# A four-layer backbone on one core: the opening of layer 0 by pairs of feature blocks, and its later modulation weights outside the weight ring

**Profiler page.** How to read it: one execution, slowest core, us unless ns; L and a number is a source line. 1 busy time by engine, 2 the same in 40 slices (tenths; PEclk the granted TensorE clock), 3 DMA queues, 4 the chain that set the end, 5 groups by cost and what they waited for, 6 DMA issues and landing times.

```text
span 2406.9 us, 35733 instructions
## 1 busy us (share of the span) xinstructions
PE 2325.8 (97%) x13820; PEld 1890.7 (79%) x13820; DVE 1734.6 (72%) x2661; ACT 1128.8 (47%) x1948; POOL 336.0 (14%) x269
## 2 busy tenths in 40 slices
PE   6899999999999989999999999899999999989998
PEld 3665888888888559888879877788888889848998
DVE  3476689998476777999875236778999845487875
ACT  3367554333342576434324443455434325286663
POOL 0000311111110004111112003422111102002110
PEclk9999999999999999999999999999999999999999
DMA  8620745556233013555553421044555635404664
GB/s 258 197 80 13 242 137 153 165 160 204 83 103 100 27 63 97 165 158 166 164 179 86 114 70 45 2 132 121 160 167 154 193 116 127 131 10 124 187 181 132
DMA packets 449420, 310.86 MB, mean 129 GB/s; under 512 B 11922, under 2 KB 404802, under 8 KB 448996
## 3 DMA queue, kind: packets, MB, share of 16 engines
q1 hardware_dynamic: 446480, 307.03, 43.1%
q10 hardware_dynamic: 2772, 1.56, 0.2%
HBM read 307.50 MB, written 1.05 MB: 128 GB/s over the span
## 4 chain that ended last, share of the span: by engine, by line
PE 83%; DVE 7%; ACT 4%; DMA 3%; issue 2%; ACTq 0%; SPq 0%; DVEq 0%
PE bank L1690 73%; DMA slab_raw<-in_mod_w 2%; PE bank L1954 2%; PE bank L1974 1%; PE bank L2018 1%; DVE slab_lo L1045 1%; ACT p L791 1%; DVE stat L1316 1%; ACT hb L608 1%; DVE q_part L1375 1%; PE bank L1768 1%; ACT pt L803 1%; ACT slab_hi L593 1%; DVE h_lo L1110 1%; PE bank L1760 0%
## 5 line engine op out<-in xcount | busy, mean ns | idle before, releaser
L1690 PE MATMUL bank<-h_hi,slab_hi 128*128 128x512 f32 (+1 forms) x2416 | 841.1, 348 | 4.5 <-DVE h_lo L1110 2.6
L1690 PE MATMUL bank<-h_lo,slab_hi 128*128 128x512 f32 (+1 forms) x2416 | 828.9, 343 | 0.0
L1690 PE MATMUL bank<-h_hi,slab_lo 128*128 128x512 f32 (+1 forms) x2416 | 828.7, 343 | 0.0
L1045 DVE TENSOR_TENSOR slab_lo<-slab_raw,slab_hi 128x1024 fp32r<-128x1024 f32 (+1 forms) x388 | 526.6, 1358 | 268.1 <-ACT slab_hi L593 266.8
L593 ACT ACTIVATE slab_hi<-slab_raw 128x1024 fp32r<-128x1024 f32 (+1 forms) x388 | 400.8, 1034 | 303.8 <-PE bank L1690 223.6
L1690 PEld LDWEIGHTS bank<-h_hi,slab_hi 128*128 128x128 f32 x2416 | 458.1, 190 | 87.6 <-issue 22.2
L1690 PEld LDWEIGHTS bank<-h_lo,slab_hi 128*128 128x128 f32 x2416 | 458.5, 190 | 53.9 <-issue 1.4
L1690 PEld LDWEIGHTS bank<-h_hi,slab_lo 128*128 128x128 f32 x2416 | 458.2, 190 | 53.8
L1019 ACT ACTIVATE conv<-bank,prm 128x512 f32<-128x512 f32 (+1 forms) x176 | 127.5, 724 | 447.8 <-PE bank L1690 447.8
L1070 DVE SCALAR_TENSOR_TENSOR mod_sum<-slab_raw,cond_wide,mod_sum 128x512 f32<-128x512 f32 x420 | 316.3, 811 | 0.6 <-DMA slab_raw<-in_mod_w 0.6
L1690 PE MATMUL bank<-g_hi,slab_hi 128*128 128x512 f32 (+1 forms) x788 | 272.0, 345 | 0.0
(11 more groups left out here) (246 smaller groups left out, 2660.8 us busy)
## 6 DMA issues: line engine op xcount, KB each, us to landing
slab_raw<-in_ffn_w_up SPq DMA_DIRECT2D x176, 512.0 KB, 3.9
slab_raw<-in_mod_w SPq DMA_DIRECT2D x168, 512.0 KB, 4.6
slab_raw<-in_ffn_w_down SPq DMA_DIRECT2D x64, 512.0 KB, 3.6
slab_gap<-in_mod_w SPq DMA_DIRECT2D x24, 512.0 KB, 8.9
slab_raw<-in_ffn_w_down SPq DMA_DIRECT2D x32, 384.0 KB, 3.2
slab_raw<-in_b_w_qkv SPq DMA_DIRECT2D x24, 512.0 KB, 3.8
slab_raw<-in_c_w_in SPq DMA_DIRECT2D x24, 512.0 KB, 3.8
slab_raw<-in_d_w_qkv SPq DMA_DIRECT2D x24, 512.0 KB, 3.7
```

Source lines behind the costliest of these rows:

```text
L1045: nc.vector.tensor_tensor(wlo[slot][:, 0:w], raw[of][:, 0:w], whi[slot][:, 0:w].bitcast(f32), ALU.subtract).then_inc(s_lo, 1)
L1690: ins = mm(out, l, r, start=first and n == 0, stop=last and n == 2, skip_group_check=parted)
```

**Timings so far.**

| what | us |
|---|---|
| median of 3 runs (lowest, highest) | 2410.19 (2409.68, 2411.97) |
| the profiled execution's own time | 2408.71 |
| its span, from first to last instruction | 2406.9 |
| mean granted TensorE clock of the span | 0.992 of full |

**Computes.**

```python
m_lat = (cond_lat @ mod_w[i] + mod_b[i]).reshape(bsz, N_MOD, 1, dm)
m_ctx = (cond_ctx @ mod_w[i][:, :n_ctx_mod * dm] + mod_b[i][:n_ctx_mod * dm]).reshape(n_ctx_mod, dm)
h_lat = x_lat * (1.0 + m_lat[:, 1]) + m_lat[:, 0]
h_ctx = x_ctx * (1.0 + m_ctx[1]) + m_ctx[0]
...
x_lat = layer_norm(alpha * x_lat + m_lat[:, 2] * y_lat, ln1_g[i], ln1_b[i])
```

**Modification.** The opening goes by pairs of feature blocks. Pair pr (0 to 3) has four slabs of its own: shift and scale for just its 256 features (`open_items`). All 16 slabs of part 0 get places of their own, `open_raw[0..15]`, in memory that the attention uses later; they no longer pass through the ring, and SP issues them without a wait. SP's order becomes, for each pair: its four slabs, its 256 features of the tokens, and for pairs 0 and 1 two dense slabs. Per pair, PE multiplies the four slabs, turns the tokens and the modulation; DVE and ACT make the scale (shift is read from `modT` directly) and modulate. PE puts steps of tiles 0 to 3 between the pairs: tiles 0 and 1 with pairs 0 and 1 as they come, tiles 2 and 3 with both, then all four with pairs 2 and 3. Ahead of pair 2's slabs PE multiplies constants seven times, 256 columns each, into a bank whose content is not used.

The 20 slabs of part 1 leave the ring too. They go into `open_raw[3..10]`, in turn (`late_slot`); SP issues the first eight behind dense slab 5, and then four each ahead of dense slabs 8, 9 and 10, each behind a wait for the slab that its place held before. PE waits for them in groups of four (`late_loads`) and multiplies 6, 2, 3, 3, 3 and 3 after tiles 3 to 8, none after tile 9. In the loop over tiles `split` moves ahead of the square on ACT and ahead of the norm on DVE. The gap slabs share the semaphores `early_loaded`.

```diff
 def mods_after(phase, tile):
     if phase == "qkv":
-        return range(0) if tile % 2 == 0 else range(2 * tile - 2, 2 * tile + 2)
+        return range(*((0,) * 2, (0,) * 2, (0,) * 2, (0, 6), (6, 8), (8, 11), (11, 14), (14, 17), (17, 20), (0, 0))[tile])
     return range(3 * tile, 3 * tile + 3) if tile < 4 else range(0)
+def open_items(pr):
+    return [(pr // 2 + 2 * which, pr % 2, q) for which in range(2) for q in range(2)]
+def late_slot(m):
+    return 3 + m % 8
+def late_loads(m):
+    return m // 4 % PAIRS, 64 * (2 + m // 16)
...
     for m in range(16):
-        order.append(("mod", m))
         mods.append(mod_items(0)[m])
...
-                add_mods(1, mods_after("qkv", ft))
+            mods.extend(mod_items(1))
...
+        open_raw = [place(f"slab_open{s}", [P, SLAB], at=at) for s in range(16)]
...
         def input_bank(k):
-            return bank[k] if k < 6 else bank[k - 4]
+            return bank[4 + k % 2]
...
+            def load_open(pr):
+                for n, item in enumerate(open_items(pr)):
+                    sp.dma_start(open_raw[4 * pr + n][:].rearrange("p (k c) -> p k c", k=4), open_source(*item)
+                                 ).then_inc(early_loaded[pr], 16)
+            for pr in range(PAIRS):
+                load_open(pr)
+                if pr == 0:
                     load_rows(slice(0, 2), s_rows)
-                if place == 8:
-                    load_tokens(slice(0, 2 * P), s_tok)
-                if place == 17:
-                    load_tokens(slice(2 * P, 4 * P), s_tok_2)
-                if place == 18:
-                    load_tokens(slice(4 * P, D), s_tok_3)
-                if place == 20:
+                load_tokens(slice(2 * P * pr, 2 * P * pr + 2 * P), tok_in[pr])
+                if pr < 2:
+                    load(2 * pr)
+                    load(2 * pr + 1)
+            def load_late(ms):
+                for m in ms:
+                    if m < 8:
+                        sp.wait_ge(s_mod_used, late_slot(m) + 1)
+                    else:
+                        sp.wait_ge(s_mod_used, 16 + m - 7)
+                    sp.dma_start(open_raw[late_slot(m)][:].rearrange("p (k c) -> p k c", k=4), mod_source(16 + m)
+                                 ).then_inc(early_loaded[late_loads(m)[0]], 16)
+            for place in range(SLOTS, len(order)):
+                if place == 6:
                     load_rows(slice(2, 8), s_rows_2)
                     c = slice(K_COS, K_EPS)
                     sp.dma_start(cst[:, c], a["k_const"][:, c]).then_inc(s_rope, 16)
+                    load_late(range(0, 8))
+                if 8 <= place <= 10:
+                    load_late(range(4 * place - 24, 4 * place - 20))
...
                 for ft in range(10):
+                    if ft:
+                        split(n + AHEAD)
                     n += 1
...
+                act.wait_ge(s_tok_t, 2 * pr + 1)
+                nc.scalar.activation(xn[:, 2 * pr, :], input_bank(2 * pr)[:], ACT.Copy).then_inc(s_x0, 1)
+                if pr < 2:
...
+                if pr < 2:
+                    split(2 * pr)
+                act.wait_ge(s_x0, pr + 1)
+                act.wait_ge(s_x0_odd, pr + 1)
                 for p in range(2):
                     modulate(0, p, pr)
-            splits_to(AHEAD)
+                if pr < 2:
+                    split(2 * pr + 1)
...
+            def open_row_copy(pr):
+                c = slice(NB // 2 * (pr % 2), NB // 2 * (pr % 2) + NB // 2)
+                dve.wait_ge(s_mod_used, 4 * (pr + 1))
+                if pr >= 2:
+                    dve.wait_ge(s_mod_t, pr - 1)
+                nc.vector.tensor_copy(mod_row[:, c], MOD_ACC[:, c]).then_inc(s_mod_row, 1)
+            def open_evacuate(pr):
+                dve.wait_ge(s_mod_t, pr + 1)
+                dve.wait_ge(s_rows_v, 1)
+                gs, bs = slice(pr // 2, pr // 2 + 3, 2), slice(2 * (pr % 2), 2 * (pr % 2) + 2)
+                of = MOD_T[:, 0:N_MOD * DT * 2].rearrange("p (b g s) -> p g b s", b=4, s=2)
+                to = modT[0][:].rearrange("p (g b) s -> p g b s", b=4)
+                bias_b = prm[:, 0:N_MOD * DT].rearrange("p (g b) -> p g b", b=4)
+                for s in range(2):
+                    ins = nc.vector.tensor_tensor(to[:, gs, bs, s], of[:, gs, bs, s], bias_b[:, gs, bs], ALU.add)
+                ins.then_inc(s_mod_in, 1)
+                dve.wait_ge(s_mod_in, pr + 1)
+                k = slice(2 * pr, 2 * pr + 2)
+                nc.vector.tensor_scalar(coef[0][:, 0:2, k], modT[0][:, DT + 2 * pr:DT + 2 * pr + 2, :].rearrange("p k s -> p s k"),
+                                        1.0, None, ALU.add).then_inc(s_coef, 1)
...
+                if part == 1:
+                    group, filled = late_loads(m)
+                    pe.wait_ge(early_loaded[group], filled)
+                    slab = open_raw[late_slot(m)]
+                else:
+                    slot, filled = raw_slot("mod", n)
+                    pe.wait_ge(loaded[slot], filled)
+                    slab = raw[slot]
...
+                def open_slabs(pr, which):
+                    pe.wait_ge(early_loaded[pr], 64)
+                    if pr >= 2 and which == 0:
+                        pe.wait_ge(s_mod_row, pr - 1)
+                    for q in range(2):
+                        g, h, _ = open_items(pr)[2 * which + q]
+                        for j in range(P // TILE):
+                            z = cond_pad - 2 * g + TILE * (4 * q + j)
+                            ins = mm(MOD_ACC[TILE * j:TILE * j + TILE, NB // 2 * h:NB // 2 * h + NB // 2], cond_wide[:, z:z + TILE],
+                                     open_raw[4 * pr + 2 * which + q][:, NB // 2 * j:NB // 2 * j + NB // 2],
+                                     start=pr == which == q == 0, stop=pr == 3 and which == q == 1, skip_group_check=True)
+                        ins.then_inc(s_mod_used, 1)
...
+                def open_dense(j, *steps):
+                    split_ready(j)
+                    if steps[0] == 0 and j == 2:
+                        pe.wait_ge(s_rows_v, 1)
+                    for pr in steps:
+                        pe.wait_ge(s_hlo, h_steps(0, 1, pr) + 1)
+                        for k in (2 * pr, 2 * pr + 1):
+                            wc = slice(k * P, (k + 1) * P)
+                            ins = three(bank[(fg + j) % 4][:], whi[j][:, wc], wlo[j][:, wc], h_hi[:, k, :], h_lo[:, k, :],
+                                        k == 0, k == DT - 1)
+                    if steps[-1] == PAIRS - 1:
+                        ins.then_inc(s_used, 1)
+                open_slabs(0, 0)
+                pe.wait_ge(s_lam_p, 1)
+                mm(bank[5][:, 0:2], ones[0:HD, :], small[0:HD, 9:11], start=True, stop=True).then_inc(s_lam_d, 1)
+                open_slabs(0, 1)
+                pe.wait_ge(s_rows, 16)
+                turn_rows(2, 0, 2)
+                open_inputs(0)
+                open_turn(0)
+                open_dense(0, 0)
+                open_dense(1, 0)
+                open_slabs(1, 0)
+                open_slabs(1, 1)
+                open_inputs(1)
+                open_turn(1)
+                for _ in range(7):
+                    mm(bank[(fg + 3) % 4][:, 0:LAT], average, cst[:, 0:LAT], start=True, stop=True)
+                open_slabs(2, 0)
+                open_dense(0, 1)
+                open_dense(1, 1)
+                open_slabs(2, 1)
+                open_inputs(2)
+                open_turn(2)
+                open_dense(2, 0, 1)
+                open_slabs(3, 0)
+                open_dense(3, 0, 1)
+                open_slabs(3, 1)
+                open_inputs(3)
+                open_turn(3)
+                for j in range(4):
+                    open_dense(j, 2)
+                pe.wait_ge(s_mod_in, PAIRS)
+                pe.wait_ge(s_rows_2, 16)
+                turn_rows(6, 2, 6)
+                turn_rows(7, 6, 8)
...
+                    if ft < 4:
+                        open_dense(ft, 3)
+                    else:
                         group_free(fg + ft)
-                        project(n, bank[(fg + ft) % 4], h_hi, h_lo, slice(0, T), done=s_used)
-                    n += 1
+                        project(n + ft, bank[(fg + ft) % 4], h_hi, h_lo, slice(0, T), done=s_used)
```

More of the change, by code:

```diff
@@ L321, in build_program @@
         loaded = [sem(f"slab_loaded{s}") for s in range(SLOTS)]
-        gap_loaded = [sem(f"gap_slabs_loaded{s}") for s in range(3)]
+        early_loaded = [sem(f"early_slabs_loaded{s}") for s in range(PAIRS)]
         s_hi, s_lo, s_used = sem("slab_hi_ready"), sem("slab_lo_ready"), sem("slab_used")
@@ L1260, in qkv_norm_rope @@
                     n += 1
+                    if ft:
+                        split(n - 1 + AHEAD)
                     if ft >= 1:
@@ L1738, in mod_slab @@
                 n = mods_before(part) + m
-                slot, filled = raw_slot("mod", n)
-                pe.wait_ge(loaded[slot], filled)
```

(43 more changed lines are left out.)

131 lines of the change are left out of this document (47 added, 84 removed).

**Effect.** Run time went down by 0.79%.

The changed kernel takes 2391.32 us (median of 4 runs, 2390.34 to 2393.02) against 2410.38 for the kernel before (4 runs, 2409.68 to 2411.97): a ratio of 0.9921, 95% interval 0.9904 to 0.9938, 19.1 us less. The forecast was 2394. The profiled execution took 2390.34 against 2408.71. A second set of five runs gave 2392.53 and a ratio of 0.9927 (0.9914 to 0.994).

The account below looks back on a forecast made before the run. Bound by the order in a ring of four, not bandwidth. Projection at 34.4 + 79.5 + 3.2 = 117.1 us (15.1 gained), attention 0.9, together 16.0: 2392.7 profiled, median 1.5 above, so 2394; range 2387 to 2402.

Parts of the forecast that it names:

- rival (3): Opening: thirty transfers queued at once share the engines evenly, pair 2 near 57 us, time 2417 us; chance 0.05.
- rival (2): Tiles before the value projection: later slabs hold PE three or four times for 1.9 us; gain 9, 2401 us; chance 0.06.
- That row (304 GB/s): Opening transfers: the earlier trace's rate from 28 to 48 us with dense slabs in the mix, used for pair 2's landing.
- the late end: Opening: pair 2's last slab lands at 35.0 us, with 304 GB/s from dense slab 0 on.
- rival (1): Opening: it stays at half clock, PE reaches pair 2 at 41 us; gain 9, 2401 us; chance 0.10.
- 79.5 + 3.2: From pair 2 to the value projection: 79.5 us of PE work plus 3.2 us of new waits.
- The wait before the last squares: Behind tile 9: no slabs left to cover, so squares 9 wait 1.4 us for root 8.
- The loss at squares 1 to 3: First tiles: each square needs the root before, ACT takes 3 us against 2.3 on PE; about 0.8 us lost.
- the 1 us for short pieces: Pair 2 to the value projection: a dozen short pieces, each behind a fresh semaphore, cost 1 us, an estimate.
- Gain 0.9 (bounds 0 and 1.5): Attention's start: values end about 2.1 us behind the projection instead of 3.0, as the first output-weight slab lands earlier.

Follow-up runs that it names:

- the edit that covers it: The changed kernel with the last three later slabs moved from behind tile 8 to behind tile 9, before its squares: 2391.47 us, a single time.
- an experiment: The kernel before with one constant product of 512 columns between the turn of the second modulation part and the first scores: ratio 1.0007 (0.9995 to 1.0019).
- the pairs alone: The changed kernel with the 20 later slabs through the ring again, and splits and slabs in the order of before: 2407.91 us, ratio 0.999.
- the real work: The changed kernel with the first dense steps of tiles 2 and 3 ahead of pair 2, replacing four of seven constants, their slabs split earlier: 2391.19 us.

**Why the prediction was right, and where it was not.**

**Transfers.** Pair 2 was forecast to land between 32.6 and 35.0 us and to be taken at 34.4: it began at 34.62, and at 34.06 to 35.28 in the other kernels that waited for it. The slower rival (3) did not come, pair 0 was in at 11.44, but its condition was not met either: the prediction had SP issue all of the opening at once, and the timeline has SP still issuing pair 2's slabs at 21.65 to 26.95 us. The thirty transfers never stood in the queue together, so what would happen if they did stays untested. The later slabs cause no wait, as worked out, and rival (2) is gone. The rule of the Trainium skill's page "DMA: Bandwidth & Descriptors" (Specifications) for pieces of 512 bytes put pair 2 at 32.6; the timeline has it 2.0 us later, and the row's rate gave the better end. That row (304 GB/s) read the loss too large, though, since it also holds times when SP waited: with dense slabs in the mix the changed kernel moved 331 and 326 GB/s in the two windows above. Worked out as it is written, 2.75 MB at 347 GB/s and 6.82 at 304 from 5 us on, the late end is 35.3 and not 35.0. Two more slips change nothing: the 5.05 us between the first and the fourth slab are three spacings and the tables, not five spacings, and in rival (3) 40 and 18.7 make 58.7, not 57.

**PE up to pair 2.** The first dense step began at 21.73 us where 23 was worked out, most of it since the eight turns at 16.17 took 1.14 us and not 1.97; its 12 matmuls took 5.2 us at the low clock, not 4.2. Pair 1's slabs, at 26.91, ran at the full rate (32 matmuls in 1.94 us, as 16 had taken at 11.44), so behind the pause the clock was down for the first dense step alone, and rival (1) did not come. The constants took 3.27 us of 3.0. PE would have waited from 33.3, half a microsecond earlier than forecast.

**From pair 2 to the projection.** The sum was 79.5 + 3.2 = 82.7 us; it measured 81.44, 79.58 of it busy and 1.86 idle, and, with the clock down after a longer wait, 83.06. The wait before the last squares was 1.53 of 1.4, and the edit that covers it gave back 1.6. The loss at squares 1 to 3 was 0.2 of 0.8, in a single wait of 0.19 us at 64.26. No run shows the 1 us for short pieces, which came from no row: beside the waits for roots 0.14 us is left idle. The projection was forecast at 117.1 and began at 116.06 and 117.68 in the two profiles.

**What was mis-sized: the attention's start.** The prediction's term there was "Gain 0.9 (bounds 0 and 1.5)", read from the late values in the earlier trace rows. The end was right: values are ready 2.3 us behind the projection (2.1 forecast). The start was not a constant of the kernel before. Against the first profile the term measured 0.7 (the values end 16.8 us earlier, the projection begins 16.1 earlier), and half clock added 1.4 that I had not seen. Against the other two profiles it is 0, as the values were not late there. That the mean of the three, low clock included, still comes to 0.7 (22.93 us against 22.22), near the forecast, is luck.

**The size.** Over all profiles the projection begins at 132.16, 133.49 and 131.76 in the kernel before, 132.5 in the mean, and 116.9 in the changed one: 15.6 us gained, where 15.1 was forecast. The medians differ by 19.1. Of the 3.5 us between, 0.7 is the attention's start in the mean of the profiles. Most of the rest, 2.3 in the mean, lies where nothing in the order of the work explains it: behind the first product with values the kernel before took 2250.4, 2253.6 and 2252.9 us, the changed one 2250.2 and 2249.7, and the experiments 2250.0 to 2253.3. Whether the changed kernel is really 2 us shorter there, or these few runs fell so, is open. The forecast of 2394 had the mechanism right; its gain came out 3 us short, most of it behind the stretch that it worked out.

**What to carry to other kernels.**

Where a small ring feeds an engine, look first at what stands ahead of its refills in the issuing queue: places of their own for 20 slabs were worth 11.8 us for the same bytes, and the better opening was worth 2.5 alone and 7.3 (19.1 less 11.8) with them. Before a term is built on a stall or a low clock of one profile, profile the same kernel again: here two plain repeats showed that the stall and the low clock come and go, where an experiment had seemed to prove a cause. An idle stretch is better filled with work moved forward than with constants: the first dense steps of two tiles won 2.5 us at the same place.

**What the runs showed of the hardware that was not expected.**

The granted clock was 0.50 behind waits for pair 2 of 1.94 and 2.97 us, and stayed at 1.00 behind waits of 0.33 to 1.54 us there (five kernels). At the attention's start it is not so plain: with the same wait of about 0.3 us for the values, the clock fell in two profiles (the pairs alone, the real work) and stayed in ten others. What decides there, these runs don't show.

SP's issues slow down once transfers are under way: 2.05 us for the first four slabs of the changed kernel, 4.96, 5.30 and 5.75 for the next three groups of four. That is 1.2 to 1.4 us an issue, hardly less than the 1.5 that a slab takes to move, so a list without waits did not make a deep queue here.

The clock column does not fit the durations in the opening: it says 1.00 for 4 to 26 us in the earlier trace rows, while a slab took 1.08 us there and half of that later. In the changed kernel, too, two slabs (16 matmuls) took 1.94 us at 11.44 and 1.07 at 34.62.
